# A hybrid encoder layer on eight cores: the first products run in rounds with the w_ada pieces, pool groups alternate with other products, and x of later tiles comes in by channel

## The chip, the cores and the metric

The kernel runs on the 8 NeuronCores of one Trainium2 chip. Each core takes one of the 8 batch elements and all weights, so no core waits for another. The metric is the device time of the slowest core, in microseconds. On each core TensorE (PE) multiplies matrices, VectorE (DVE) and ScalarE (ACT) work element by element and empty PSUM, GpSimd (POOL) does the small root computations and issues the transfers that cast float32 to bfloat16, and SyncE (SP) issues the other transfers.

## The reference

For one core, x is 4096 x 1024, float32, and c one row of 1024.

```
mod = silu(c) @ w_ada + b_ada;  shift, scale, gate = split(mod, 3)
h = rmsnorm(x, g_norm) * (1 + scale) + shift
pv, pg, q, k, v, gg, a_low, mg_pool, mg_gla = split(h @ w_in)
pooled = trailing mean of pv over 2, 4, 8, 16 tokens (one window per 256 channels) - pv
y_pool = (pooled @ w_pool_group) * pool_scale * silu(pg)
log_a  = log_sigmoid(a_low @ w_alpha_up + b_alpha) / 16
o      = gated linear attention(q, k, v, log_a), 4 heads, state carried along the sequence
y_gla  = rmsnorm(o, g_gla_head) * silu(gg)
merged = sigmoid(mg_pool) * (y_pool @ w_pool_out) + sigmoid(mg_gla) * (y_gla @ w_gla_out)
out    = rmsnorm(x + gate * (merged @ w_out), g_final)
```

Scale and shift need a third of w_ada each, and no product with w_in can start before they are there, unless it starts channel by channel: channel block k of h (128 of the 1024 channels) needs scale and shift of that block only.

## The kernel before, in words

The sequence is cut into 8 tiles of 512 tokens. Tiles 0 and 1 (the pair) are worked together while the weights come in; tiles 2 to 7 follow one by one. Weights come as blocks of 512 output columns (128 x 4096, 1 MB in bfloat16, 2 MB as float32 in HBM). GpSimd's transfers load and cast them for the pair, in the order of the list PAIR; SP then writes each block in bfloat16 to a scratch tensor (wscr), and tiles 2 to 7 read their blocks from there, into six slots in turn (TURN, ENTER). In PAIR an entry names a block, its place in the fast memory, the step behind whose place in the program GpSimd issues the load, the product that must be done first, and the block whose copy to wscr must be done first.

One list of steps, written out by hand (`steps`, `pair_steps`, `tile_steps`), gives the order for all engines. Each engine walks through this list and does its share of every step, in order; semaphores join the engines. A step that waits on one engine holds back what stands behind it on that engine. `psum_turns` gives PSUM banks in the same order: a ring of six banks, banks 6 and 7 for the attention output O, bank 7 for the w_ada columns. A product needs its bank to have been emptied (`bank_free`).

The steps that the change and the prediction speak of:

- XL loads 128 rows of x (SP). XA computes the mean square of each row (ScalarE L690, GpSimd L1007 and L1009) and scales the rows (VectorE L811). XP transposes them on TensorE (L569), and XF applies scale and shift on the way out of PSUM, four channel blocks on VectorE (L829), four on ScalarE (L696). The result is hT, channels by tokens.
- ada: products of one column of silu(c) with w_ada (L558); mod makes scale and shift of them. gat0 and gat1 (ada 4 and 5) give gate.
- pg, pv, gg, q, k, mgp, mgg, wpo and wgo are products of 8 matmuls each (`columns`, L529), 128 channels x 512 tokens a piece; v and wo are of 16 (`rows`, L541), 128 tokens x 1024 channels.
- FM folds the pool weights into w_in's pool columns on TensorE (L599); VectorE casts the result (L841). al, up, us and ux make the decay factors: ScalarE's exponential and logarithm, VectorE's scan (L836), ScalarE's exponentials.
- pv feeds the pool chain on VectorE (L917 to L938), one chain for two products; on VectorE wgo is the merge (L959, L961); wo is evicted by VectorE (L966), and fin (ScalarE L739, GpSimd L1041 and L1043, VectorE L971) normalises its rows before ys stores them.

In the kernel before, the start runs thus: x of tile 0 and four blocks of w_ada come in (x of tile 1 waits for these four, L1070 to L1073), XA and XP for tile 0, ada 0 to 3, mod, XF; then the pool gates of tile 0 (pg), XA and XP of tile 1, FM, and the rest. All tiles take x through XA, XP and XF. At the end of the last tile the four wo are followed by the four fin.

Of the kernel before, what the change touches and what calls it, by code (L numbers as in the profile page):

```python
# [8 lines left out]
F32 = mybir.dt.float32  # L9
# [6 lines left out]
D = 1024  # L16
T = 512
# [5 lines left out]
BLOCK = {"scl0": ("w_ada", 1024), "scl1": ("w_ada", 1536), "shf0": ("w_ada", 0), "shf1": ("w_ada", 512),  # L23
         "gat0": ("w_ada", 2048), "gat1": ("w_ada", 2560),
# [13 lines left out]
PAIR = [("scl0", "s0", ("setup", 0, 0), None, None), ("scl1", "s1", ("setup", 0, 0), None, None),  # L38
# [3 lines left out]
        ("v0", "yoA", ("ada", 0, 1), None, None), ("v1", "yoB", ("ada", 0, 1), None, None),  # L42
# [23 lines left out]
TURN = (5, 0, 1, 4, 2, 3)  # L66
ENTER = {5: (("S2", 1, 3), ("m", "dS", 1, 3), None), 0: (("mgg", 1, 3), ("m", "mgg", 1, 3), "mgg0"),
         1: (("mgg", 1, 7), ("m", "mgg", 1, 7), "mgg1"), 4: (("wgo", 1, 7), ("e", "wgo", 1, 7), None),
# [53 lines left out]

def pair_steps():

    out = []
    for m, j in enumerate(POOL):
        out.append(("pg", 0, j))
        if 3 <= m < 7:
            out.append(("XA", 1, m - 3))
# [1059 lines left out]
```

## Time and profile before

| What | Value |
|---|---|
| Runs shown (us) | 1299.11, 1544.95, 1545.5 (median 1544.95) |
| Profiled execution | 1298.77 us, cores 1294.0 to 1297.2, granted clock 0.991 to 0.994 |
| Span of the slowest core | 1297.2 us |
| TensorE busy | 1226.6 us (95%) |
| VectorE, ScalarE, GpSimd busy | 664.6, 528.6 and 160.7 us |
| Moved by the DMA engines | 226.92 MB |

Busy times are shares of the whole span; a stage has to be read by itself. Matmuls overlap in the records: one of 512 columns is shown with some 0.38 us, and they follow one another faster than that. An entry "A <- B" in the list of waits means that A's engine stood idle until B released it. A stretch of the list in order of time gives start, length, engine, line and operation, the number of instructions joined, and in brackets the idle time before.

### The profile page before, as it was taken

Reading aid. Unit: us, or ns where it says so; the run is one execution under the profiler, and the core shown is the slowest. Engines: PE = TensorE matmul, PEld = TensorE weight load, DVE = VectorE, ACT = ScalarE, POOL = GpSimd, SP = SyncE. Lnnn points to the kernel's source line nnn. Section 1 sums busy time; section 2 is a strip of 40 time slices with the busy share of each in tenths; the row PEclk is TensorE's granted clock in tenths of the full one; section 3 lists DMA queues with packets and bytes.
Section 4 is the critical chain, followed back from the end, with each engine's and each line's share of the span. In section 5 each row is a group of like instructions: output and inputs, shape, how many; then the busy total and the mean of one; then the engine's idle time right before and its main releaser. Section 6 shows DMA issues by size and latency. Waiting matters only on the chain.

```text
span 1297.2 us, 19432 instructions; the slowest of 8 cores (1294.0 to 1297.2 us)
## 1 busy us (share of the span) xinstructions
PE 1226.6 (95%) x6628; PEld 599.4 (46%) x6628; DVE 664.6 (51%) x893; ACT 528.6 (41%) x1011; POOL 160.7 (12%) x295
## 2 busy tenths in 40 slices
PE   1569899999999999999999999999999999999996
PEld 1334445554444554445544455445544455444542
DVE  1147833444858244573446543583445734475335
ACT  1344146434153452536434364244525364343531
POOL 2201001111113010011101210021100111012001
PEclk9979999999999999999999999999999999999999
DMA  9999916958655663546535574366634465345531
GB/s 169 202 200 211 207 50 147 208 122 189 221 194 172 219 225 133 162 158 232 195 131 170 178 238 170 125 206 212 227 133 169 156 227 197 129 146 177 205 123 65
DMA packets 38544, 226.92 MB, mean 175 GB/s; under 512 B 4400, under 2 KB 4656, under 8 KB 17200
## 3 DMA queue, kind: packets, MB, share of 16 engines
q1 hardware_dynamic: 34272, 197.70, 44.5%
q0 software_dynamic: 4176, 27.99, 14.1%
q8 instruction: 55, 0.90, 0.3%
q14 instruction: 41, 0.34, 0.1%
HBM read 215.90 MB, written 37.75 MB: 196 GB/s over the span
## 4 chain that ended last, share of the span: by engine, by line
PE 84%; DVE 7%; DMA 5%; issue 2%; ACT 1%; POOL 0%; DVEq 0%; SPq 0%; POOLq 0%; ACTq 0%
PE ps L529 61%; PE ps L541 15%; DMA arena<-w_blk 3%; DVE arena L917 2%; DMA arena<-x 2%; PE ps L653 1%; PE ps L639 1%; PE ps L646 1%; PE ps L640 1%; DVE arena L959 1%; PE ps L569 1%; DVE arena L966 1%; DVE arena L922 1%; PE ps L618 1%; PE ps L599 1%
## 5 line engine op out<-in xcount | busy, mean ns | idle before, releaser
L529 PE MATMUL ps<-arena 128*128 128x512 bf16 x4096 | 900.1, 380 | 10.2 <-DMA arena<-w_blk 6.4
L529 PEld LDWEIGHTS ps<-arena 128*128 128x128 bf16 x4096 | 398.9, 98 | 481.5 <-issue 16.4
L541 PE MATMUL ps<-arena 128*128 128x512 bf16 x1024 | 227.7, 379 | 5.5 <-DVE arena L966 4.7
L541 PEld LDWEIGHTS ps<-arena 128*128 128x128 bf16 x1024 | 98.5, 98 | 126.5 <-issue 13.5
L917 DVE TENSOR_TENSOR arena<-arena 128x1024 f32<-128x1024 f32 (+3 forms) x80 | 98.8, 1235 | 50.3 <-ACT arena L771 43.0
L727 ACT CAST arena<-ps 128x1024 bf16<-128x1024 f32 x32 | 32.4, 1013 | 139.5 <-PE ps L541 139.5
L811 DVE TENSOR_SCALAR arena<-arena 128x1024 bf16<-128x1024 f32 x32 | 24.1, 753 | 125.5 <-POOL arena L1009 125.5
L884 DVE SCALAR_TENSOR_TENSOR arena<-arena,ps 128x256 f32<-128x256 f32 x128 | 53.0, 476 | 53.9 <-PE ps L646 53.9
L944 DVE TENSOR_TENSOR arena<-ps,arena 128x512 bf16<-128x512 f32 x64 | 44.1, 689 | 66.5 <-PE ps L529 66.2
L971 DVE SCALAR_TENSOR_TENSOR arena<-arena 128x1024 f32<-128x1024 f32 x32 | 40.7, 1278 | 63.2 <-POOL arena L1043 63.2
L966 DVE TENSOR_TENSOR arena<-ps,arena 128x1024 f32<-128x1024 f32 x32 | 39.0, 1219 | 63.2 <-PE ps L541 63.2
L756 ACT ACTIVATE arena<-ps 128x256 bf16<-128x256 f32 x128 | 47.4, 384 | 57.7 <-PE ps L640 57.7
L783 ACT ACTIVATE arena<-ps 128x512 bf16<-128x512 f32 x64 | 38.1, 597 | 75.4 <-PE ps L529 75.2
L1036 POOL COPY arena<-arena 128x32 f32<-128x32 f32 x32 | 21.0, 655 | 367.2 <-ACT arena L771 367.2
L771 ACT COPY arena<-ps 128x512 f32<-128x512 f32 x64 | 36.4, 590 | 70.5 <-PE ps L529 44.1
L759 ACT ACTIVATE arena<-arena 128x256 bf16<-128x256 f32 x128 | 54.5, 496 | 21.7 <-DVE arena L884 21.7
L959 DVE TENSOR_TENSOR arena<-ps,arena 128x512 f32<-128x512 f32 x64 | 44.1, 689 | 34.8 <-PE ps L529 24.4
L780 ACT ACTIVATE arena<-ps 128x512 bf16<-128x512 f32 x64 | 37.3, 596 | 59.8 <-PE ps L529 59.3
L900 DVE TENSOR_TENSOR arena<-ps,arena 128x1024 bf16<-128x1024 bf16 x32 | 22.0, 687 | 69.6 <-PE ps L653 67.8
L777 ACT ACTIVATE arena<-ps 128x512 bf16<-128x512 f32 x64 | 37.6, 600 | 43.1 <-PE ps L529 42.3
L746 ACT ACTIVATE arena<-ps 128x512 bf16<-128x512 f32 x64 | 36.8, 591 | 36.1 <-PE ps L529 35.6
L938 DVE SCALAR_TENSOR_TENSOR arena<-arena 128x512 bf16<-128x512 f32 x64 | 45.6, 752 | 5.5 <-DVE arena L922 4.8
(93 smaller groups left out, 930.5 us busy)
## 6 DMA issues: line engine op xcount, KB each, us to landing
arena<-wscr SPq DMA_DIRECT2D x120, 1024.0 KB, 6.8
arena<-x SPq DMA_DIRECT2D x64, 512.0 KB, 8.0
arena<-w_blk POOLq DMA_DIRECT2D x26, 1024.0 KB, 17.7
wscr<-arena SPq DMA_DIRECT2D x20, 1024.0 KB, 12.4
y<-arena SPq DMA_DIRECT2D x32, 512.0 KB, 8.1
arena<-w_pool_group POOLq DMA_DIRECT2D x1, 512.0 KB, 32.0
arena<-g_final SPq DMA_DIRECT2D x1, 512.0 KB, 36.8
arena<-w_alpha_up POOLq DMA_DIRECT2D x1, 128.0 KB, 27.3
```

The lines of the kernel that those rows point to most:

```text
L529: r = eng.matmul(pb, lhsT=sl[:, k, c0:c0 + 128], rhs=rhs[:, k, :], start=(k == 0), stop=(k == 7))
L541: r = eng.matmul(pp[:, cb * 512:(cb + 1) * 512], lhsT=lhs[:, k, s * 128:(s + 1) * 128], rhs=sl[cb][:, k, :], start=(k == 0), stop=(k == 7))
L756: eng.activation(out=junk[:, hs], in_=pO[:, hs], func=AF.Square, accum_out=stat[:, c:c + 1]).then_inc(S["o_sq"], 1)
L759: eng.activation(out=S_bf[:, h, :], in_=A_f[:, h, :], func=AF.Copy, scale=decay[ti % 2][:, h, i:i + 1]).then_inc(S["s_bf"], 1)
L783: eng.activation(out=ypool[o][:, i, :], in_=ps1("mgg", ti, i), func=AF.Sigmoid).then_inc(S["e_mgg"], 1)
L884: r = eng.scalar_tensor_tensor(out=A_f[:, h, :], in0=A_f[:, h, :], scalar=dec[:, h:h + 1], in1=pD[:, h * 256:(h + 1) * 256], op0=ALU.mult, ...
L917: eng.tensor_tensor(out=dst[:, :, lo:528], in0=src[:, :, lo:528], in1=src[:, :, lo - m:528 - m], op=ALU.add).then_inc(S["p_add"], 1)
L938: r = eng.scalar_tensor_tensor(out=ypool[o][:, c, :], in0=out[:, dc, 16:528], scalar=cols[:, 32 + c:33 + c], in1=ypool[o][:, c, :], op0=AL ...
L944: eng.tensor_tensor(out=mrg[o][:, i, :], in0=ps1("wpo", ti, i), in1=mrg[o][:, i, :], op=ALU.mult).then_inc(S["e_wpo"], 1)
L959: eng.tensor_tensor(out=tmpG[i % 2], in0=ps1("wgo", ti, i), in1=ypool[o][:, i, :], op=ALU.mult).then_inc(S["w_tmp"], 1)
L966: eng.tensor_tensor(out=yy, in0=ps1("wo", ti, i, 2), in1=yy, op=ALU.add).then_inc(S["e_wo"], 1)
L971: eng.scalar_tensor_tensor(out=yy, in0=yy, scalar=stat[:, 36 + i:37 + i], in1=gfin_bc, op0=ALU.mult, op1=ALU.mult).then_inc(S["f_out"], 1)
```

## The change

Four things are changed together.

- **The start.** Scale and shift come as eight pieces (w_mod, 128 columns of each, 1 MB as float32) behind pg1 on GpSimd's queue, all issued at once (AL). x of both tiles is loaded at once, and both tiles go through XA and XP; the transposes are copied raw to hT (XR). Then a round for each channel block i: the products of the next piece (ada), scale and shift of block i (mod), XF of block i in place (VectorE for tile 0, ScalarE for tile 1), and one matmul with channel block i for each of six pool gate products (pgk, the list EARLY), which so grow over eight rounds in six banks. GpSimd issues pg0's load, and all loads behind it, after the sixth piece's products.
- **The pair.** The remaining pool gates and FM follow; then every two pv are followed by v or gg products of tile 0. q and k of tile 0 come after that. Places, conditions and the order of loads change with it. The attention steps stand six filling products apart instead of seven.
- **x of tiles 2 to 7.** The host also gives x by channel (xT). The rows are loaded for their mean square only (XL, XA). The roots of a tile go through a 32 x 32 turn on VectorE and four small stores to DRAM (XW) and come back as one row on all partitions (XB). xT comes in four buffers (XT), VectorE multiplies each channel block by the row, and ScalarE applies scale and shift (XG): four blocks at filling product 24, four at 29. XP and XF are gone for these tiles.
- **Banks and end.** Every second wo takes banks 6 and 7. In the last tile two fin and ys stand between the wo.

The core of the diff:

```
+EARLY = [(0, 6), (0, 7), (0, 4), (0, 5), (1, 6), (1, 7)]
+PAIR = [("pg1", "s0", ("setup", 0, 0), None, None), ("pg0", "s1", ("ada", 0, 5), ("ada", 0, 5), None),
+        ("pvT1", "vt0", ("ada", 0, 5), None, None), ("pvT0", "q0", ("ada", 0, 5), None, None),
+        ("v0", "yoA", ("ada", 0, 5), None, None), ("v1", "yoB", ("ada", 0, 5), None, None),
+        ("gg0", "s0", ("pg", 1, 5), ("pg", 1, 5), "pg1"), ("gg1", "s1", ("pg", 1, 1), ("pg", 1, 1), "pg0"),
+        ("gat0", "q1", ("FM", 0, 3), ("FM", 0, 15), None), ("gat1", "m0", ("FM", 0, 3), ("FM", 0, 15), None),
+        ("q", "s2", ("pv", 1, 5), ("pv", 1, 5), "pv1"), ("k", "s3", ("pv", 1, 1), ("pv", 1, 1), "pv0"),
...
 def pair_steps():
+    out = [("pg",) + e for e in EARLY] + [("pg", 1, 4), ("pg", 1, 5), ("pg", 0, 2), ("pg", 0, 3), ("pg", 0, 0), ("pg", 0, 1), ("al", 0, 0)]
+    out += [("pg", 1, 2), ("pg", 1, 3), ("up", 0, 0), ("pg", 1, 0), ("pg", 1, 1), ("us", 0, 0), ("FM", 0, 0), ("ux", 0, 0)]
+    out += [("FM", 0, n) for n in range(1, 4)]
+    more = [[], [("v", 0, 0)], [("v", 0, 1)], [("v", 0, 2)], [("v", 0, 3)], [("gg", 0, 0), ("gg", 0, 1)], [("gg", 0, 2), ("gg", 0, 3)],
+            [("gg", 0, j) for j in range(4, 8)]]
+    for n in range(8):
+        out += [("pv", n // 4, POOL[2 * (n % 4)]), ("pv", n // 4, POOL[2 * (n % 4) + 1])] + more[n]
+    out += [("q", 0, h) for h in range(4)] + [("v", 1, 0), ("v", 1, 1)] + [("k", 0, h) for h in range(4)]
+    out += [("v", 1, 2), ("kTp", 0, 0), ("kTp", 0, 1), ("al", 1, 0), ("ada", 0, 8), ("ada", 0, 9), ("gcol", 0, 0), ("up", 1, 0), ("v", 1, 3), ("us", 1, 0)]
+    out += [("S1", 0, 0), ("gg", 1, 0), ("ux", 1, 0)] + [("gg", 1, j) for j in range(1, 4)]
+    out += [("q", 1, h) for h in range(4)] + [("k", 1, h) for h in range(4)]
...
 def tile_steps(ti, NT):
+        if nxt and f in (3, 6, 10, 13):
...
+        if nxt and f == 15:
+            out.append(("XW", ti + 1, 0))
+        if nxt and f == 4:
+            out += [("XT", ti + 1, k) for k in range(4)]
+        if nxt and f == 19:
+            out.append(("XB", ti + 1, 0))
+        if nxt and f == 24:
+            out += [("XG", ti + 1, 0)] + [("XT", ti + 1, k) for k in range(4, 8)]
...
         if nxt and f == 29:
-            out += [("XP", ti + 1, s) for s in range(NSUB)] + [("XF", ti + 1, 0)]
+            out.append(("XG", ti + 1, 1))
...
-        out += [("wo", ti, s) for s in range(NSUB)]
+        out += [("wo", ti, 0), ("wo", ti, 1), ("fin", ti, 0), ("ys", ti, 0), ("wo", ti, 2), ("fin", ti, 1), ("ys", ti, 1), ("wo", ti, 3)]
...
 def steps(NT):
+    out = [("setup", 0, 0)] + [("AL", 0, j) for j in range(8)] + [("XL", ti, s) for ti in range(2) for s in range(NSUB)]
+    for ti in range(2):
+        for s in range(NSUB):
+            out += [("XA", ti, s), ("XP", ti, s)]
+        out.append(("XR", ti, 0))
+    out.append(("ada", 0, 0))
+    for j in range(8):
+        if j < 7:
+            out.append(("ada", 0, j + 1))
+        out += [("mod", 0, j), ("XF", 0, j), ("pgk", 0, j)]
...
+        elif kind == "wo" and i % 2:
+            b0 = 6
...
         def tensor(eng):
...
+                elif step == "pgk":
+                    sl = block_in("pg1", 0)
+                    w.wait_ge(S["x_hT"], i + 1)
+                    w.wait_ge(S["x_hTa"], i + 1)
+                    for t2, j in EARLY:
+                        if i == 0:
+                            bank_free("pg", t2, j)
+                        r = eng.matmul(ps1("pg", t2, j), lhsT=sl[:, i, (j % 4) * 128:(j % 4 + 1) * 128], rhs=hT[t2][:, i, :], start=(i == 0), stop=(i == 7))
...
         def scalar(eng):
...
+                elif step == "XG":
+                    for k in range(4 * i, 4 * i + 4):
+                        w.wait_ge(S["x_mul"], 8 * (ti - 2) + k + 1)
+                        r = eng.activation(out=hTt[:, k, :], in_=xch[k % 4], func=AF.Identity, scale=g1_col[:, k:k + 1], bias=mod[:, 2 * k + 1:2 * k + 2])
...
         def vector(eng):
...
+                elif step == "XG":
+                    w.wait_ge(S["d_rb"], 16 * (ti - 1))
+                    for k in range(4 * i, 4 * i + 4):
+                        w.wait_ge(S["d_xc%d" % (k % 4)], 16 * (2 * (ti - 2) + k // 4 + 1))
+                        eng.tensor_tensor(out=xch[k % 4], in0=xch[k % 4], in1=rs_b, op=ALU.mult).then_inc(S["x_mul"], 1)
...
         def sync(eng):
...
+                elif step == "XW":
+                    w.wait_ge(S["x_turn"], ti - 1)
+                    w.wait_ge(S["d_rb"], 16 * (ti - 3))
+                    rows_ = rscr[ti % 2].rearrange("(s q) -> s q", q=128)
+                    for b in range(4):
+                        eng.dma_start(out=rows_[:, 32 * b:32 * b + 32], in_=rst[32 * b:32 * b + 4, :]).then_inc(S["d_rw"], 16)
+                elif step == "XB":
+                    w.wait_ge(S["d_rw"], 64 * (ti - 1))
+                    w.wait_ge(S["x_mul"], 8 * (ti - 2))
+                    eng.dma_start(out=rs_b, in_=rscr[ti % 2:ti % 2 + 1, :].to_broadcast([128, T])).then_inc(S["d_rb"], 16)
+                elif step == "XT":
+                    if i < 4:
+                        w.wait_ge(S["e_q"], done("q", ti - 1, 3))
+                    else:
+                        w.wait_ge(S["x_hTa"], 8 * (ti - 1) + i - 3)
+                    eng.dma_start(out=xch[i % 4], in_=dr["xT"][ti, :, i * T:(i + 1) * T]).then_inc(S["d_xc%d" % (i % 4)], 16)
```

## Rows read from the trace of the kernel before

**Rows 1.** The page, the span in 40 slices: TensorE's busy tenths, DMA's.
```profile
PE   1569899999999999999999999999999999999996
...
DMA  9999916958655663546535574366634465345531
```

**Rows 2.** TensorE's waits: who for whom; us in total, times, longest.
```profile
PE ps L569 <- DVE arena L811: 28.5, 5, 10.7
...
PE ps L541 <- DVE arena L966: 4.7, 7, 1.0
PE ps L529 <- DVE arena L862: 3.3, 1, 3.3
```

**Rows 3.** The start in order of time.
```profile
25.73 1.06 ACT L690 ACTIVATE arena<-arena 128x1024 bf16<-128x1024 f32 x1 [6.84 <-DMA arena<-x]
...
28.99 1.01 PE L569 MATMUL ps<-arena 128*128 128x128 bf16 x8 [6.97 <-DVE arena L811]
...
46.70 8.38 PE L529 MATMUL ps<-arena 128*128 128x512 bf16 x32 [6.20 <-DMA arena<-w_blk]
...
115.03 3.62 PE L541 MATMUL ps<-arena 128*128 128x512 bf16 x16
...
142.66 1.74 PE L558 MATMUL ps<-arena 128*128 128x1 bf16 x64
...
163.25 3.62 PE L541 MATMUL ps<-arena 128*128 128x512 bf16 x16
```

**Rows 4.** The queues from 6 to 8 us: packets, MB, share of 16 engines.
```profile
q0 software_dynamic: 1, 0.01, 3.5%
```

**Rows 5.** The queues from 10 to 20 us (q0 GpSimd's, q1 SP's).
```profile
q0 software_dynamic: 165, 1.22, 82.1%
q1 hardware_dynamic: 165, 0.61, 20.4%
```

**Rows 6.** The queues from 100 to 120 us, GpSimd's.
```profile
q0 software_dynamic: 290, 2.11, 73.8%
```

**Rows 7.** The queues over the whole span, from the page.
```profile
q1 hardware_dynamic: 34272, 197.70, 44.5%
q0 software_dynamic: 4176, 27.99, 14.1%
```

**Rows 8.** Line L992, GpSimd's block loads: issue to landing.
```profile
DMA to landing us min/median/max: 9.2/17.7/86.9
```

**Rows 9.** Busy time by stretch: span, engines, granted clock, DMA share, GB/s.
```profile
70.00:80.00 10.00, 4.48 (x19) 2.78 (x20) 2.77 (x4) 1.17 (x3) 0.00 (x0) 0.50 0.99 211
```

**Rows 10.** Groups by line and shape: count, busy us, mean ns, idle before.
```profile
L696 ACT ACTIVATE arena<-ps,arena 128x512 bf16<-128x512 bf16 x32 | 22.3, 777 | 40.3 <-PE ps L569 26.0 <-DVE arena L819 14.3
...
L961 DVE TENSOR_TENSOR arena<-arena 128x512 bf16<-128x512 f32 x64 | 44.3, 692 | 7.0 <-DVE arena L959 0.5
...
L836 DVE TENSOR_TENSOR_SCAN arena<-arena 128x512 f32<-128x512 bf16 x32 | 36.5, 1202 | 14.6 <-ACT arena L711 14.6
...
L841 DVE CAST arena<-ps 128x512 bf16<-128x512 f32 x16 | 10.2, 685 | 13.9 <-PE ps L599 13.9
```

**Rows 11.** The chain that ended last, from the tiles: start, us, what.
```profile
383.13 41.44 PE ps L529 x192
...
650.69 1.79 PE ps L569 x32
```

**Rows 12.** Busy time by stretch, where XP and XF stand in a tile.
```profile
800.00:808.00 8.00, 8.00 (x68) 4.75 (x66) 2.59 (x5) 5.00 (x8) 0.00 (x0) 1.00 0.35 133
```

**Rows 13.** Line L1112, SP's block loads from wscr: issue to landing.
```profile
DMA to landing us min/median/max: 5.6/6.8/16.6
```

**Rows 14.** The end in order of time.
```profile
1286.94 0.55 POOL L1043 TENSOR_TENSOR arena<-arena 128x1 f32<-128x1 f32 x1
...
1291.07 1.40 POOL L1043 TENSOR_TENSOR arena<-arena 128x1 f32<-128x1 f32 x1
...
1292.58 1.28 DVE L971 SCALAR_TENSOR_TENSOR arena<-arena 128x1024 f32<-128x1024 f32 x1 [0.51 <-POOL arena L1043]
```

More of the change, by code:

```diff
@@ L145, in pair_steps @@
     for f, st in enumerate(fill):
-        if f % 7 == 0 and f < 56:
-            n = f // 7
+        if f % 6 == 0 and f < 48:
+            n = f // 6
             out.append(("S2", n // 4, n % 4))
@@ L184, in pair_steps @@
         if j == 4:
-            out += [("XP", 2, s) for s in range(NSUB)] + [("XF", 2, 0)]
+            out.append(("XG", 2, 1))
     out += [("wo", 0, 0), ("wo", 0, 1), ("al", 2, 0), ("wo", 0, 2), ("up", 2, 0), ("wo", 0, 3), ("us", 2, 0)]
@@ L237, in tile_steps @@
             out += [("oTp", ti, s), ("yg", ti, s)]
-        if nxt and f in (4, 10, 15, 22):
-            s = (4, 10, 15, 22).index(f)
+        if nxt and f in (3, 6, 10, 13):
+            s = (3, 6, 10, 13).index(f)
             out.append(("XA", ti + 1, s))
@@ L263, in steps @@
         out += tile_steps(ti, NT)
-    for s in range(NSUB):
-        out += [("fin", NT - 1, s), ("ys", NT - 1, s)]
+    out += [("fin", NT - 1, 2), ("ys", NT - 1, 2), ("fin", NT - 1, 3), ("ys", NT - 1, 3)]
     behind = {}
@@ L329, in psum_turns @@
                 take("XPa", ti, 0)
+        elif step == "pgk":
+            if i == 0:
+                for t2, j in EARLY:
+                    take("pg", t2, j)
+        elif step == "pg" and (ti, i) in EARLY:
+            pass
         elif step == "FM":
@@ L354, in build_nc @@
     scr = nc.dram_tensor("wscr", [len(USE), 128, 8 * 512], BF16, kind="Internal").ap()
+    rscr = nc.dram_tensor("rscr", [2, T], F32, kind="Internal").ap()
     order = steps(NT)
@@ L384, in build_nc @@
         g1_col = A.new([128, 8], F32)
-        shift_col = A.new([128, 8], F32)
+        mod = A.new([128, 16], F32)
         gate_col = A.new([128, 8], F32)
@@ L398, in build_nc @@
         xt = [A.new([128, D], F32) for _ in range(2)]
+        rsx = A.new([128, 2, 32], F32)
+        rst = A.new([128, 32], F32)
+        rs_b = A.new([128, T], F32)
         junk = A.new([128, D], BF16)
@@ L435, in build_nc @@
         hn = [A.view(offG + 2048 * i, [128, D], BF16) for i in range(4)]
+        xch = [A.view(offG + 2048 * i, [128, T], F32) for i in range(4)]
         gate_bc = A.view(offQ, [128, D], F32)
@@ L438, in build_nc @@
         on = [A.view(offG + 12288 + 2048 * i, [128, D], BF16) for i in range(2)]
-        slots = [A.new([128, 8, 512], BF16) for _ in range(4)]
+        offSlot = A.alloc(32 * 1024)
+        slots = [A.view(offSlot + 8192 * i, [128, 8, 512], BF16) for i in range(4)]
         slots += [A.view(o, [128, 8, 512], BF16) for o in (offYP1, offQ1)]
@@ L450, in build_nc @@
         diag = A.view(offG + 8192, [128, 8, 128], F32)
+        adab = [A.view(o + 4096 * i, [128, 8, 256], BF16) for o in (offY, offYP1, offSlot + 16384, offSlot + 24576) for i in range(2)]
         wT = [A.view(o, [128, 4, D], BF16) for o in (offQ, offV)]
@@ L807, in vector @@
                     w.wait_ge(S["k_const"], 1)
-                elif step == "XA":
+                elif step == "XA" and ti < 2:
                     w.wait_ge(S["x_rs"], n + 1)
@@ L811, in vector @@
                     eng.tensor_scalar(out=hn[i], in0=x_of(n)[0], scalar1=stat[:, 2 + n % 2:3 + n % 2], scalar2=None, op0=ALU.mult).then_inc(S["x_hn"], 1)
+                elif step == "XR":
+                    w.wait_ge(S["m_XP"], 4 * (ti + 1))
+                    eng.tensor_copy(out=hTt[:, 0:4, :].rearrange("p k t -> p (k t)"), in_=ps_bf("XPd", ti, 0, 2)).then_inc(S["x_raw"], 1)
                 elif step == "mod":
-                    w.wait_ge(S["m_ada"], 4)
-                    pa = ps1("ada", 0, 0)
@@ L985, in gpsimd @@
                                       channel_multiplier=-1).then_inc(S["k_fill"], 1)
+                elif step == "AL":
+                    eng.dma_start(out=adab[i].rearrange("p k n -> p (k n)"), in_=dr["w_mod"][i]).then_inc(S["d_ad%d" % i], 16)
                 elif step == "load" and ti == 0:
@@ L1163, in make_in_maps @@
     as_cols = lambda a: np.asarray(a, dtype=np.float32).reshape(-1, 128).T
+    ada = w["w_ada"][:, :2 * D].reshape(8, 128, 2, 8, 128)
     pad16 = lambda a, axis: np.concatenate([a, np.zeros_like(a)], axis=axis)
```

190 lines of the change are left out of this document (103 added, 87 removed), and 16 rows, old and new, of the table PAIR.

## The prediction

> **What bounds the kernel now.** I read the slices first. TensorE stands at nine tenths or more from the fourth slice on and at one, five and six tenths in the first three, while the DMA engines are full until about 160 us [rows 1]. So there are two regimes: a start that lives on transfers, and after it a TensorE that hardly stops. The list of TensorE's waits says the same [rows 2]: 28.5 us for normalised x (L811; five waits, the four of tile 0 and one of tile 1), 3.3 us once for VectorE's q, and 4.7 us in seven waits of the last product (wo) for its own eviction L966. Then I read the start in order of time [rows 3]: dense products begin at 46.70, v of tile 0 at 115.03, and at 163.25 the gate, pool, q and k products of tile 0 and the gate and pool products of tile 1 are behind TensorE. Last, the queues tell who gets the DMA engines [rows 4 to 8].
>
> The sum is made against the profiled execution, 1298.77 us (span 1297.2). It stands with the lowest of the three runs shown, 1299.11; their median, 1544.95, is 19% above it. The forecast is for executions like the profiled one.
>
> **The start, step by step.** While both queues have work, they alternate packet by packet: 165 packets each from 10 to 20 us, SP's at 0.20 us (20.4% of 160 engine-us over 165), GpSimd's at 0.80 [rows 5]. Over the run a 1 MB block costs 14.1% of 1297.2 over 26.7 blocks, 6.85 us of all 16 engines [rows 7]. GpSimd's queue moved its first packet just before 8 us [rows 4].
>
> *x of tile 1 no longer waits.* Eight x transfers (1.58 us of engine time each) now share with pg1 and the eight pieces. In the kernel before, the fourth landed at 25.73 [rows 3], so 17.7 us at a fifth is 2.3 transfers, and 1.7 were in at 8 us. With pg1 (8.6 us, to 16.6) 1.1 more come in. A piece's packet is half a block's, about 0.43 us, so x has 0.2/(0.2+0.43), 31%: the other 5.2 take 26 us. **The last x lands at about 42.6**; the last piece at 8 + 34.3 + 9.9 (x) + 3.1 (pg1's copy) = 55.
>
> *The new products stand behind that x.* On TensorE the transposes of both tiles come before the first w_ada product. From landing to the end of the transposes was 4.3 us (25.73 to 30.0) [rows 3]: 46.8. Behind them come the raw copies of 2048 columns (I take 2 us; four of L841's 512-column casts would be 2.8) and the first scaling (0.78 on ScalarE, behind two small instructions of VectorE) [rows 10]: the first of the 48 early products at about 49.8. A dense product takes 41.44/192, 0.216 us [rows 11]. A round is then six of them (1.3 us) and the next piece's 16 small ones (1.74/4, 0.44 [rows 3]); the scaling hides beside it. The early products end near 65, so most of them run after their pieces landed, not beside them.
>
> *The clock in these rounds.* After 6.2 us without work 32 products took 8.38 us, where 32 of 0.216 are 6.9; in the stretch 70 to 80 us, where TensorE worked 4.5 of 10 us, the granted clock was 0.50, that is 1.2 GHz [rows 3, 9]. I take one such slow beginning, 1.5 us, because the rounds leave no pause; the bounds are 0 and, with all 48 at twice 0.216, 10 us.
> The Trainium skill (TensorE: Matmul & The Clock Gate, section "HAM oscillation — how this bites in real kernels") says that short groups with a transfer's wait between them run at half clock every time. The trace shows it for single groups (the 8.38 us). By that the sum would be 1285, the rival below.
>
> *pg0's load waits for the sixth piece's product,* which comes at about 58.3. GpSimd's other work up to there is over; behind this wait stand all later loads. A block alone lands 9.2 us after its issue [rows 8]: pg0 at 68. **Between 55 and 61 the DMA engines have nothing to do**, and all that follows shifts. wal, wup, wpg and pg0's copy take 8 us, pvT1 lands at 83, pvT0 with g_final's rows at 91.4. From 100 to 120 us GpSimd's queue moved 2.11 MB, 9.9 us for a block, since copies to wscr alternate with it [rows 6]: v1 lands at 111.
>
> *TensorE meanwhile:* 10 more gate groups (1.73 each), al and up to 84; the folding then waits for VectorE, whose four scans (1.2 each) now stand ahead of all 16 casts (0.69) [rows 10], and ends near 98 (the scans can start only behind ScalarE's work on up, near 86); two pool pairs to 105. Then it waits for v1 until 111. This is what is late next: the waits for x turn into a later start and this wait. From v on there are 28 groups of 1.73, 48.3 us: q begins at 159.3 (its block lands at about 158). That is the work that stood at 163.25 before but for gate's 1.74 us [rows 3]: 2.2 us won. The wait of 3.3 on VectorE is in it, since the pool pairs now alternate with v and gg. Against it I take 1.5 us near q of tile 1, where ScalarE's exponentials stand ahead of three gate evictions (bounds 0 and the 3.3 just named). **Start: -1**, between +8 (x only with the last piece, at 55: 12 us later, less the slack) and -8 (loads without the gap).
>
> **The tiles.** *Six transposed inputs go:* 32 transposes in 1.79 us each time [rows 11], on TensorE's own line: **-10.8**. *wo in other banks:* the seven waits go, **-4.7**; bounds 0 and 4.7, and I take it all since odd ones use the pair of banks that O left long before.
>
> *x as channels costs TensorE nothing as long as it stays covered.* VectorE loses four scalings and four evictions and gets eight multiplications of about 0.69 (L961's kind) and a small turn; ScalarE gets four more scalings of 0.78. From 800 to 808 us VectorE worked 2.59 us and ScalarE 5.00, and TensorE all of it [rows 10, 12]. The order is tight, though: root values to DRAM, back as rows, four multiplications, ScalarE, four more transfers, four multiplications, and then the merge (wgo), where VectorE has two instructions of 0.69 in every 1.73 us. The last four multiplications must end before the first merge eviction, five products after their place; with 2.8 us of work and the second transfers landing some 6 us after issue I count 2 to 3 us to spare. On SP, XB's wait for the four small stores holds up later weight loads, by a landing or so; these are issued five blocks (20 products, 34 us) ahead and land in 6.8 at the median, 16.6 at most [rows 13]. The added 12.6 MB are 6% of what the two queues moved [rows 7], and the engines stand at about two thirds there [rows 1]. I take 0; bounds 0 and what the slow rival gives.
>
> **The end.** The last scaling began at 1292.58; three other scalings had stood ahead of it, and beside them GpSimd's root for the last rows took 1.40 us where the one before took 0.55 [rows 14]. With two of them moved ahead, that root is short and the last scaling starts near 1291.1: **-1.5**; bounds 0 and 2.5.
>
> Sum: 1298.8 - 1 - 10.8 - 4.7 - 1.5 = 1280.8; forecast **1280**, by itself 1273 to 1288.
>
> **Rivals.**
> *The loads don't break off* (0.18). If x gets more than 31%, the rounds follow the pieces and the sixth product is done by 49; pg0 then follows the last piece without the gap. Worth the gap, 6.5 us: 1273. For it: until 8 us GpSimd's queue moved next to nothing [rows 4], so x has a lead that I know only through the fourth landing. Against it: the equal packet counts.
> *Half clock in all rounds* (0.13). 8.7 us more, of which five eighths reach pg0's load and so v1: 5.4 us, 1285. For it: the 0.50 above; against it: no waits once x is there.
> *The channels come late* (0.11), the one that ends on the other side. Place: the second four transfers, issued only after ScalarE has used the first four. Price: past the 2 to 3 us to spare, each microsecond goes through the merge, which can't catch up, to wo, in each of six tiles. It decides from about 6 us of lateness on (3 + 18/6), a landing 12 us after issue: 1300; at the slowest block's 16.6 us [rows 13] it would be 1322. Against it: 6.8 is usual, and from 800 to 808 the DMA engines were a third busy [rows 12].
> That the products don't run beside the pieces, as the change says they do, is already in the forecast (0.58).
>
> **How the numbers follow.** The range leaves out the late channels and the ends of the rest: 1267 to 1297. Faster by over 2% means below 1272.8: half of the first rival and the forecast's lower end, 0.16. Slower by over 2% (above 1324.7) needs channels worse than the slowest block: 0.04. Within 2%, about what a measurement tells from no change: 0.80.
>
> **What would show it.** In the profile after: last x at 42 to 43, first early product near 50, pg0's issue near 58, a wait of TensorE for w_blk before v near 105 to 111, q near 159, transposes of x in the start alone, no wait of wo for L966, a last scaling 1.5 us earlier. A wait of wo for the merge in every tile would be the channels; an early product before 45 would speak for the first rival. The forecast is wrong if VectorE, not the loads, holds the pool products.

## The result and the profile after

The changed kernel takes **1282.14 us** (median of five runs, lowest 1280.38). It stands to the kernel before as **0.9868, 95% interval 0.9844 to 0.9892**; this ratio leaves out the runs in which the clock of one die was lowered, which the medians hold, and is the number to go by. The time lies 2 us above the forecast and inside its range. The direction is another matter: 1.3% is five times the interval's half-width of 0.24%, so the change made the kernel faster, where the forecast put 0.80 on no change.

The profiled execution has a span of 1280.6 us on its slowest core, core 5. On its page [rows 1, 7]:

```profile
PE   1588999999999999999999999999999999999997
...
DMA  9799935949965676447644576355754575445531
...
q1 hardware_dynamic: 42240, 211.87, 47.2%
q0 software_dynamic: 4752, 27.99, 14.2%
```

A slice is 32 us. TensorE's third is at 8 in place of 6 and its fourth at 8 in place of 9, and the DMA engines, full in their second slice before, are at 7 there. TensorE's waits [rows 2]: who for whom, us in total, times, longest.

```profile
PE ps L628 <- DVE arena L879: 39.0, 8, 11.4
PE ps L582 <- DMA arena<-w_blk: 3.7, 1, 3.7
...
PE ps L570 <- DMA arena<-w_blk: 2.0, 2, 1.2
```

The waits for the wo eviction and for VectorE's q are gone. L628, the transposes of x, now holds all eight of the start; L582 is v's, and its wait for v1 is new. The start in order of time [rows 3], with the last x, the first early product, pg0's issue, v of tile 0, q, and v of tile 1:

```profile
42.81 1.06 ACT L749 ACTIVATE arena<-arena 128x1024 bf16<-128x1024 f32 x1 [4.34 <-DMA arena<-x]
...
50.20 2.72 PE L615 MATMUL ps<-arena 128*128 128x512 bf16 x6 [2.28 <-ACT arena L758]
...
59.45 0.63 POOL L1076 DMA_DIRECT2D arena<-w_blk  x1 [14.39 <-PE ps L604]
...
111.04 5.30 PE L582 MATMUL ps<-arena 128*128 128x512 bf16 x16 [3.67 <-DMA arena<-w_blk]
...
162.01 7.07 PE L570 MATMUL ps<-arena 128*128 128x512 bf16 x32 [0.78 <-DMA arena<-w_blk]
...
190.83 5.24 PE L582 MATMUL ps<-arena 128*128 128x512 bf16 x16
```

The 16 products at 111.04 and at 190.83 take 5.30 and 5.24 us where 16 others take 3.62. The windows show that the granted clock had fallen there (0.55 and 0.50), and show the gap in the loads (busy time of the engines, granted clock, DMA share, GB/s):

```profile
55.00:60.00 5.00, 5.00 (x67) 2.93 (x66) 2.20 (x9) 2.09 (x3) 0.55 (x1) 1.00 0.01 1
...
112.00:114.00 2.00, 2.00 (x7) 0.69 (x5) 1.75 (x3) 0.00 (x0) 0.21 (x1) 0.55 1.07 229
...
192.00:194.00 2.00, 2.00 (x6) 0.76 (x5) 0.00 (x0) 2.00 (x4) 0.00 (x0) 0.50 0.00 0
```

From 55 to 60 us the DMA engines moved 1 GB/s. On core 5 the last of the loads queued behind this gap, v1, landed at 110.7 us. To see what a tile takes, follow one small product that stands once in each: al of tiles 2, 3 and 7. Before:

```profile
359.59 0.61 PE L579 MATMUL ps<-arena 128*32 128x512 bf16 x8
...
518.58 0.62 PE L579 MATMUL ps<-arena 128*32 128x512 bf16 x8
...
1123.30 0.62 PE L579 MATMUL ps<-arena 128*32 128x512 bf16 x8
```

and after, on core 5:

```profile
360.07 0.62 PE L638 MATMUL ps<-arena 128*32 128x512 bf16 x8
...
515.47 0.61 PE L638 MATMUL ps<-arena 128*32 128x512 bf16 x8
...
1109.31 0.61 PE L638 MATMUL ps<-arena 128*32 128x512 bf16 x8
```

At tile 2 nothing is won (+0.5 us), though one tile's transposes are already gone there. From tile 3 to 7 a tile takes (1109.31 - 515.47)/4 = 148.46 us in place of 151.18. **All of the gain on the slowest core comes from the tiles and the end.** The end [rows 14]:

```profile
1275.61 0.55 POOL L1132 TENSOR_TENSOR arena<-arena 128x1 f32<-128x1 f32 x1
```
```profile
1276.26 1.28 DVE L1053 SCALAR_TENSOR_TENSOR arena<-arena 128x1024 f32<-128x1024 f32 x1 [1.37 <-POOL arena L1132]
```

The last root is 0.55 in place of 1.40, the last scaling 16.3 us earlier.

One reading was not foreseen. The cores, all of 1294.0 to 1297.2 before, now part:

```profile
core 4: 1269.0 us, clock 0.995
core 5: 1280.6 us, clock 0.993
```

In each pair of neighbours (0 and 1, 2 and 3, ...) one core falls behind the other, and the tiles take 148.46 us on both. Core 4 begins v of tile 0 without a wait and at full clock, where core 5 began at 111.04:

```profile
102.65 3.61 PE L582 MATMUL ps<-arena 128*128 128x512 bf16 x16
```

At al of tile 1 they are at 176.15 and 187.17. On core 4 the start did gain: al of tile 2 stands at 348.47, and stood at 358.58 before. The metric is the slowest core, so what the start does on the core of a pair that comes second is what counts.

The experiments were timed in four groups, each beside the kernel before, whose median there was 1299.3, 1297.5, 1296.9 and 1297.2 us. Times of different groups are compared by their ratios to it; 0.001 is 1.3 us. The edits are given in short form.

### The profile page after: what moved, and what is told of

Its sections match the earlier page's. It is cut to its first block, busy times and chain, and to the rows that moved or that the text cites. A ratio compares the mean times of both kernels' runs of the same rounds, so it can differ in the third digit from the quotient of the medians.

```text
span 1280.6 us, 19308 instructions; the slowest of 8 cores (1269.0 to 1280.6 us)
## 1 busy us (share of the span) xinstructions
PE 1219.1 (95%) x6436; PEld 590.2 (46%) x6436; DVE 669.9 (52%) x915; ACT 551.5 (43%) x1039; POOL 157.6 (12%) x299
## 4 chain that ended last, share of the span: by engine, by line
PE 86%; DMA 10%; DVE 1%; ACT 1%; issue 1%; SPq 1%; POOL 0%; DVEq 0%; POOLq 0%; ACTq 0%
PE ps L570 61%; PE ps L582 17%; DMA arena<-w_blk 5%; DMA arena<-x 4%; PE ps L712 1%; PE ps L705 1%; PE ps L698 1%; PE ps L699 1%; PE ps L615 1%; PE ps L677 1%; PE ps L686 1%; PE ps L646 0%; DVE arena L1041 0%; DVE arena L1043 0%; SPq L1162 0%
## 5 line engine op out<-in xcount | busy, mean ns | idle before, releaser
L570 PE MATMUL ps<-arena 128*128 128x512 bf16 x4048 | 884.4, 379 | 2.0 <-DMA arena<-w_blk 2.0
L582 PE MATMUL ps<-arena 128*128 128x512 bf16 x1024 | 230.9, 383 | 4.2 <-DMA arena<-w_blk 3.7
L582 PEld LDWEIGHTS ps<-arena 128*128 128x128 bf16 x1024 | 99.7, 99 | 126.5 <-issue 13.9
L847 ACT ACTIVATE arena<-ps 128x512 bf16<-128x512 f32 x64 | 37.0, 594 | 54.9 <-PE ps L570 54.4
L850 ACT ACTIVATE arena<-ps 128x512 bf16<-128x512 f32 x64 | 36.0, 593 | 50.3 <-PE ps L570 50.3
L918 DVE TENSOR_TENSOR_SCAN arena<-arena 128x512 f32<-128x512 bf16 x32 | 36.5, 1204 | 31.3 <-ACT arena L778 31.3
L844 ACT ACTIVATE arena<-ps 128x512 bf16<-128x512 f32 x64 | 37.0, 602 | 36.6 <-PE ps L570 35.4
L813 ACT ACTIVATE arena<-ps 128x512 bf16<-128x512 f32 x64 | 36.8, 590 | 34.2 <-PE ps L570 33.7
## 6 DMA issues: line engine op xcount, KB each, us to landing
wscr<-arena SPq DMA_DIRECT2D x20, 1024.0 KB, 14.8
```

The costliest lines, as they stand in the source:

```text
L570: r = eng.matmul(pb, lhsT=sl[:, k, c0:c0 + 128], rhs=rhs[:, k, :], start=(k == 0), stop=(k == 7))
L582: r = eng.matmul(pp[:, cb * 512:(cb + 1) * 512], lhsT=lhs[:, k, s * 128:(s + 1) * 128], rhs=sl[cb][:, k, :], start=(k == 0), stop=(k == 7))
```

## The experiments

**The gap in the loads: e1_loads_early**

```
-("pg0", "s1", ("ada", 0, 5), ("ada", 0, 5), None)     # and pvT1, pvT0, v0, v1
+("pg0", "s1", ("XR", 1, 0), None, None)               # issued behind the last x
```

> The five weight blocks behind pg1 (pg0, pvT1, pvT0, v0, v1) are issued by GpSimd as soon as the last x of tile 1 is normalized (about 44 us), no longer behind the product with the sixth piece of w_ada (59.4 us in the changed kernel). Theory A: on the slowest cores the start is set by that gap in the loads; then pg0 lands near 62 instead of 68, v1 near 105 instead of 111, the first product of v starts near 106 instead of 111.0 without the wait of 3.67 us and without the slow clock behind it (16 products in 3.6 us instead of 5.3), and the waits of pg and q for weights (1.2, 0.8) go: 1282 - 7.5 = 1274.6 us, and the cores that were 11 us faster gain little, so that the spans of the cores draw together (1266 to 1273). Theory B: the loads are held by the HBM traffic of the two cores of a pair, or VectorE's folding is the bound: v1 lands no earlier than 109 and the time stays within 2 us of 1282.

1274.64 us, ratio 0.9810 (0.9791 to 0.9829), spans 1269.4 to 1273.2. On core 5 the DMA engines are at 0.97 in the stretch that was empty, and v starts 5.5 us earlier, without a wait and at full clock:

```profile
55.00:60.00 5.00, 5.00 (x66) 2.85 (x65) 1.84 (x9) 1.70 (x3) 0.00 (x0) 1.00 0.97 143
```
```profile
105.52 3.62 PE L582 MATMUL ps<-arena 128*128 128x512 bf16 x16
```

Theory A holds in place and size: the cores that were ahead gained nothing, the slowest 7 us. On core 5 v1 landed at 100.5 us, 10.2 earlier than in the changed kernel; v came only 5.5 earlier, so something else holds it now (e7 below). The gap is what parted the cores: without it they lie together. In the changed kernel core 4 issued pg0 at 57.30 and had it by 66.4 us (when its copy was issued), core 5 issued it at 59.45 and had it by 69.9. From there on the DMA engines were full on both, and core 4 moved more. The stretch from 65 to 100 us on core 4, then on core 5:

```profile
65.00:100.00 35.00, 30.79 (x166) 16.44 (x168) 14.12 (x20) 19.86 (x25) 2.33 (x5) 0.90 1.02 193
65.00:100.00 35.00, 28.99 (x156) 14.99 (x155) 12.17 (x17) 20.85 (x27) 1.06 (x2) 0.90 1.01 176
```

v1 landed at 102.2 and 110.7: a lead of 2.2 us at the issue of pg0 had become 8.5. In all sixteen pairs of the profiled runs with this start (the changed kernel, e3, e4, e5) the core that issued pg0 later, by 0.3 to 3.2 us, had it 2.3 to 5.5 us later; which core of the pair it was changed from run to run. The order can turn over behind pg0: of cores 0 and 1 of the changed kernel, core 0 was first to issue, and v1 landed at 107.3 and 107.0. With all loads queued early every core has started v by 105.6.

**What x of tile 1 is worth: e2_x1_behind_pieces**

```
+if ti == 1: wait for d_ad0 ... d_ad7     # ahead of SP's x of tile 1
```

> The four transfers of x of tile 1 wait until all eight pieces of w_ada have landed (about 55 us), as they waited for w_ada in the kernel before; nothing else changes. Theory A (x of tile 1 gates the rounds of the early products, and the sixth round's piece gates the loads of weights, one for one): last x lands near 62 instead of 42.6, the first early product starts near 69 instead of 50.2, pg0 lands near 86 instead of 68 and v1 near 128 instead of 111; what follows v moves with it by some 17 us less the 6 us of the rounds' pacing by the pieces: 1282 + 11 to 17 = 1293 to 1299 us. Theory B (the rounds are paced by the pieces and TensorE catches up while the weights land): within 3 us of 1282.

1295.16 us, ratio 0.9972 (0.9961 to 0.9984): 13.5 us slower than the changed kernel. The first early product moves to 63.82 and v on the slowest core to

```profile
125.06 5.30 PE L582 MATMUL ps<-arena 128*128 128x512 bf16 x16 [3.82 <-DMA arena<-w_blk]
```

13.6 and 14.0 us later. The chain x, rounds, sixth piece, pg0, v1 passes a delay on one for one. Theory A, at its lower end: the rounds' pacing by the pieces gives nothing back. With x of tile 1 held until the pieces are in, the other parts together are worth 0.3%.

**wo's banks: e3_wo_own_ring**

```
-elif kind == "wo" and i % 2:
-    b0 = 6
```

> The second output block of wo is put back in the ring of six banks, where it was before; nothing else changes. The forecast's term: seven waits of 0.67 us for the wo evictions, 4.7 us in all, five or six of them in tiles 2 to 7. Theory A (the term holds): the wait of PE for the wo eviction is back with 4 to 5 us, the period of a tile goes from 148.46 to about 149.1, time 1282 + 4 = 1286 us. Theory B (the wait only hid another and something else shortened the tiles): no such wait or another in its place, 1282 +- 1 us.

1287.70 us, ratio 0.9912 (0.9895 to 0.9929): 5.7 us slower. TensorE's waits for the wo eviction and the merge are back,

```profile
PE ps L580 <- DVE arena L1046: 4.1, 6, 0.7
...
PE ps L580 <- DVE arena L1041: 1.9, 2, 1.4
```

and a tile takes (1116.33 - 519.11)/4 = 149.30 us:

```profile
519.11 0.62 PE L636 MATMUL ps<-arena 128*32 128x512 bf16 x8
...
1116.33 0.62 PE L636 MATMUL ps<-arena 128*32 128x512 bf16 x8
```

The term holds: 0.84 us a tile, 5.0 us over six. The rest of the 5.7 lies within the scatter of the start.

**Late channels: e4_channels_late**

```
-f == 24: XG(0), XT 4 to 7          f == 29: XG(1)
+f == 29: XG(0), XT 4 to 7          behind the second wgo: XG(1)
```

> In tiles 2 to 6 the two halves of the channels' scaling (and the transfers of x as channels between them) stand some 8 us later in the order: the first behind the 30th filling product in place of the 25th, the second behind the second wgo product in place of the 30th filling product. In the changed kernel the merge products' evictions had 4.0 us to spare behind them on VectorE. Theory A (the prediction's reading: each microsecond that VectorE is late goes through the merge, which cannot catch up, to the end of the tile): 8.6 - 4.0 = 4.6 us in each of five tiles, 1282 + 23 = 1305 us. Theory B (merge evictions are shorter than the products that feed them, so VectorE catches up within the eight of a tile): under 1 us a tile, 1282 to 1287 us.

1283.97 us, ratio 0.9882 (0.9865 to 0.9899): 1.8 us slower, which the intervals don't tell from nothing, where the prediction's reading asked for 23. VectorE on core 4:

```profile
793.39 0.69 DVE L1044 TENSOR_TENSOR arena<-arena 128x512 bf16<-128x512 f32 x1
794.00 2.49 DVE L914 TENSOR_TENSOR arena<-arena 128x512 f32<-128x512 f32 x4
796.41 0.69 DVE L1042 TENSOR_TENSOR arena<-ps,arena 128x512 f32<-128x512 f32 x1
...
797.81 0.68 DVE L1042 TENSOR_TENSOR arena<-ps,arena 128x512 f32<-128x512 f32 x1
```

The four multiplications stand in the middle of the merge, and behind them a merge comes every 1.40 us (796.41 to 797.81) instead of every 1.73: a third of a microsecond is caught up with each. Left over at wo are six waits, 2.4 us in all on the slowest core, and a tile takes 149.06 us there and 148.94 on core 4, half a microsecond more than 148.46. Theory B. With the 4.0 us that VectorE idles ahead of the merge in the changed kernel, the place of the channels is not tight.

**The transposes alone: e5_transposes_back**

```
+if kind == "gg" and ti >= 2 and j < 4:      # 32 a tile, results unused
+    eight transposes into the bank, ahead of the product
```

> The changed kernel with 32 transposes put back on TensorE in each of tiles 2 to 7 (eight ahead of each of the first four products of gg, into the bank that the product then overwrites; their results are not used). The forecast's term: 1.79 us of TensorE for the transposes of a tile. Theory A (the transposes that the channels took away were all on the path): the period of a tile goes from 148.46 to about 150.25, time 1282 + 6 x 1.79 = 1293 us. Theory B (part of the gain of the tiles came from what the transposes had set free on VectorE and ScalarE, or TensorE has room for them): clearly under 10 us, period under 149.8.

1288.69 us, ratio 0.9935 (0.9913 to 0.9956). On core 5:

```profile
509.86 0.61 PE L641 MATMUL ps<-arena 128*32 128x512 bf16 x8
...
1110.86 0.62 PE L641 MATMUL ps<-arena 128*32 128x512 bf16 x8
```

That is 150.25 us a tile, 1.79 more, to the hundredth. The total rose by 8.7 us and not by 10.7. The start, the same program, scatters: in the profiled execution al of tile 2 stands at 352.71 on this core, where it was 360.07. That scatter goes with the parting of the cores.

**The order of the pool pairs: e6_pools_together** (on e1)

```
-out += [pool pair n] + more[n]
+out += [all eight pool pairs], then all of more (v, gg)
```

> e1_loads_early with the eight pairs of pool products of the pair of tiles again one behind the other, and the products of v and gg behind them, as in the kernel before; nothing else changes. Theory A (the alternation is what took TensorE's wait of 3.3 us for the pool's buffers away): such a wait is back, on VectorE's chain of some 5 to 8 us a pool group against 6.9 us of TensorE a pair of products; with the two longest groups of tile 1 behind those of tile 0 3 to 8 us are lost, 1274.6 + 3 to 8 = 1278 to 1283 us. Theory B (the evictions and VectorE keep up in either order): 1274.6 +- 1.5.

1286.32 us, ratio 0.9915 (0.9897 to 0.9933): 13.6 us slower than e1, more than either theory gave. TensorE waits for ScalarE's evictions of the pool products (L840) and, behind those, of v (L796):

```profile
PE ps L584 <- ACT arena L840: 4.7, 1, 4.7
...
PE ps L572 <- ACT arena L840: 2.2, 1, 2.2
PE ps L584 <- ACT arena L796: 2.0, 1, 2.0
```

ScalarE's evictions were late because they waited in their turn for VectorE's pool chain (L1017 and L1006), from 100 to 155 us:

```profile
ACT arena L840 <- DVE arena L1017: 19.7, 4, 6.4
```

TensorE's three waits are 8.9 us; the products behind them ran slow (5.80 us for 16 after the 4.7 us, 5.30 and 8.75 for 16 and 32 after the other two), which adds 5.5. Theory A, at twice its price: once the loads are early, the pool chain on VectorE is hidden by the alternation alone.

**The folding: e7_al_up_early** (on e1)

```
-pg0 2,3  pg0 0,1  al  pg1 2,3  up  pg1 0,1  us  FM
+pg0 2,3  al  pg0 0,1  up  pg1 2,3  pg1 0,1  us  FM
```

(pg0 and pg1 are here the gate products of tile 0 and of tile 1.)

> e1_loads_early with al and up of tile 0 two gate products earlier in the order, so that ScalarE's exponentials and VectorE's scans (4.57 us) are done before the first folded block is cast. Theory A (with the gap in the loads gone, the folding's casts on VectorE, behind the scans, set the start): folding ends near 94.5 in place of 98.6 on every core and the first product of v starts 4 us earlier, 1274.6 - 4 = 1270.6 us. Theory B (the landing of v1 sets it again as soon as the folding is faster): the wait of that product for v1 is back on the slowest core, 1273 to 1274.6 us, and the spans of the cores drift apart again.

1268.81 us, **ratio 0.9783 (0.9768 to 0.9798)**, spans 1263.9 to 1267.4: the fastest of all. On the slowest core:

```profile
81.36 4.57 DVE L918 TENSOR_TENSOR_SCAN arena<-arena 128x512 f32<-128x512 bf16 x4 [19.60 <-ACT arena L778]
85.85 9.63 DVE L923 CAST arena<-ps 128x512 bf16<-128x512 f32 x16
```
```profile
99.66 3.61 PE L582 MATMUL ps<-arena 128*128 128x512 bf16 x16
```

The scans begin at 81.36 instead of 86.83 (the slowest core of e1), v at 99.66. No product waits for v1 on any core, but it lands only 0.3 to 3.6 us ahead of its product, at 94.9 to 99.5. Theory A: once the gap is closed, VectorE's scans and casts set the start. By the ratios it is 3.5 us, by the medians 5.8; the 4 us expected lie between.

**The copies: e8_copies_behind_v1** (on e7)

```
+if name in ("pg0", "pg1"): wait for v1      # ahead of the copy to the scratch
```

> e7_al_up_early with the two copies of pg1 and pg0 to the scratch in DRAM (1 MB each, issued at 18.4 and 63.8 us in e1_loads_early) held until v1 has landed. Theory A (the loads up to v1 share the DMA engines, busy throughout, with these copies): v1 lands some 5 to 7 us earlier, no product of v waits for it on any core, the folding alone sets the start: first product of v near 101.5, 1270.5 us or less, cores within 3 us of each other. Theory B (copies and loads do not hinder each other): as e7_al_up_early within 1 us.

1271.65 us, ratio 0.9801 (0.9784 to 0.9819), 2.3 us slower than e7 by the ratios. On core 7 v1 had landed by 86.13, the issue of the released copies, and v started at 97.30; but gg0, gg1 and q were queued behind the copies:

```profile
149.57 9.99 PE L570 MATMUL ps<-arena 128*128 128x512 bf16 x32 [3.75 <-DMA arena<-w_blk]
```

Theory A fails in the time: the wait moved to q. Its mechanism holds. From issue to landing the loads of v0 and v1 took, on core 7 in e7 and then in e8 (shortest, median, longest; v1 is the longest):

```profile
DMA to landing us min/median/max: 44.6/48.3/51.9
```
```profile
DMA to landing us min/median/max: 34.7/37.5/40.3
```

With its issue at 47.6 and 45.8, v1 landed at 99.5 and at 86.1; on all cores it landed at 94.9 to 99.5 in e7 and at 85.1 to 86.7 in e8, 9 to 14 us earlier. So the copies do hold the loads up. That v starts no earlier for it (97.3 to 100.0, in e7 97.5 to 100.2) fits what e7 showed: VectorE's casts set it.

**Four tries at what was left** (e9 and e12 on e7, e10 on e9, e11 on e10)

```
e9   kTp  al  v(1,3)  up  us ... gg 0 to 3 of tile 1  ada 8, 9
e10  + copy of pg1 only after pg0 has landed
e11  + pieces of w_ada issued behind x 4, 5 and 6 in place of ahead of all x
e12  al  v(1,2)  up  kTp  v(1,3)  us  ada 8, 9
```

> e7_al_up_early with the 64 one-column products for gate (ada 8 and 9) moved from between al and up of tile 1 to behind the fourth gg product of tile 1, and the last product of v of tile 1 put between al and up. Theory A (al, the one-column products, a wait of 0.45 us and up lower the granted clock, so that up and the 16 products behind them took 1.62 + 4.75 us in e7_al_up_early in place of 1.03 + 3.62): the wait and 1.7 us of slow clock go, 1268.8 - 2.1 = 1266.7 us. Theory B (the one-column products draw the clock down wherever they stand, or the later scans of tile 1 make a new wait): within 1 us of 1268.8, with the slow products now behind the gg products.

> e9_ada_away with the copy of pg1 to the scratch in DRAM (1 MB, issued at 18.2 us in e7_al_up_early, beside x and the pieces) held until pg0 has landed (about 60 us). Theory A (the transfers up to the last x share the DMA engines; in e8_copies_behind_v1 the early products ended 2.3 us sooner, and v1 landed by 86.1 us, 11 us before its first use): last x 2.3 us sooner, everything behind it too, no wait for v1 or q: 1266.7 - 2.2 = 1264.5 us. Theory B (the delayed copy delays gg0, gg1 and q behind it, as in e8_copies_behind_v1, where q cost 3.75 us plus a slow clock on the slowest core): 1267 us or more.

> e10_pg1_copy_held with the pieces of w_ada issued behind the first x of tile 1 instead of ahead of all x: pieces 0 and 1 after the fourth x is normalized, 2 and 3 after the fifth, 4 to 7 after the sixth. Theory A (the start is limited by the last x, which shares the queues with the pieces): last x lands near 30 in place of some 39.5, the rounds of early products begin near 37 but are paced by the pieces, whose last lands near 52 as before; early products end near 55 in place of 61, 1264.5 - 3 to 6 = 1259 to 1262 us, with v1 the next to be late. Theory B (the loads bind: every byte up to v1 must pass in any order): 1264.5 +- 1, with a wait of v for v1.

> e7_al_up_early with al of tile 1 ahead of the third product of v of tile 1, up directly behind that product, then kTp, the last product of v, and the one-column products (ada 8 and 9) behind it. What e9_ada_away lost is thought to be ScalarE's exponentials of tile 1, pushed 3 us back by the product of v ahead of up, so that the gates' evictions were late (TensorE's wait for them 3.1 us in place of 1.5, and 40 products behind it in 10.48 us in place of 8.65). Theory A (that is what was lost, and a slow clock comes behind a wait of TensorE, not behind one-column products): up starts about 1 us earlier than in e7_al_up_early, no wait between al and up, up and 16 products of v in 1.03 + 3.62 us, the wait for the gates' evictions at most 1.5 us: 1268.8 - 2 = 1267 us. Theory B (the one-column products with the small products around them draw the clock down): the products behind ada 8 and 9 take half as long again, 1268.8 +- 1 us.

None gained on e7: 1272.90 (0.9816, 0.9801 to 0.9830), 1272.08 (0.9811, 0.9797 to 0.9826), 1276.00 (0.9841, 0.9825 to 0.9857) and 1269.68 us (0.9786, 0.9773 to 0.9800). In e9, on its slowest core:

```profile
186.28 1.74 PE L604 MATMUL ps<-arena 128*128 128x1 bf16 x64
187.88 1.89 PE L570 MATMUL ps<-arena 128*128 128x512 bf16 x8
...
196.82 10.48 PE L570 MATMUL ps<-arena 128*128 128x512 bf16 x40 [3.12 <-ACT arena L813]
```

The eight products behind the one-column ones run at full clock (1.89); the 40 behind a wait of 3.12 us for the late gates' evictions do not (10.48, in e7 8.79). The new wait is what theory B names second; its first half, the one-column products, falls. But the time, 4 us above e7, lies outside both theories. e10 measures the same as e9: the held copy is worth nothing that shows. In e11 the early products ended 7.9 us sooner (55.7 against 63.6 in e10), as theory A has it, and more than all of it came back as a wait for v1, so that the time lies above both theories:

```profile
102.36 6.53 PE L583 MATMUL ps<-arena 128*128 128x512 bf16 x16 [7.04 <-DMA arena<-w_blk]
```

In e12 the waits for L813 and between al and up were gone, and on core 5 nothing ran slow, but a wait of 1.53 us for ScalarE's exponentials stood in their place. The time fits theory B and its mechanism does not, since the 96 products behind the one-column ones took 20.88 us, full clock. That e9's loss is ScalarE's lateness fits this, but what else e12 traded was not separated.

## Why the prediction was right in time and wrong in direction

Two steps failed: the chances that were drawn from the sum, and in the sum the term of the start.

**The chances: "How the numbers follow".** The sum came to 1280.8, and its own range, 1273 to 1288, lies wholly below 1298.8. Each term of the tiles was read from repeating rows. Then the text took 2% as "about what a measurement tells from no change" and put 0.80 on that band. The comparison tells 0.24%: eight of the ten runs of the kernel before in the first group lie within 1.4 us of each other (1298.39 to 1299.75). A forecast of -1.4% with a range that leaves no change out is a forecast of faster; with 0.11 for the late channels and a little for the range's upper end off, some 0.85 belonged there.

**The start: -1 forecast, 2.3 us lost.** At al of tile 2 core 5 stands at +0.5 with one tile's transposes (1.79) already gone: the start and the pair's part lost 2.3, so 3.3 us are missing against the forecast. The times of the chain were right: last x 42.81 (42.6), first early product 50.20 (49.8), pg0's issue 59.45 (58.3), the empty stretch at 55 to 60 (55 to 61), v at 111.04 (111). What was wrong is the step behind v, "28 groups of 1.73, 48.3 us: q begins at 159.3". q began at 162.01, 2.7 us later: the wait for v1 was priced at itself, but the 16 products behind it took 5.30 us, 1.7 more than at full clock, and q's own weights were waited for 0.8. The kernel before had shown such a price, behind its wait for VectorE's q on core 5:

```profile
158.12 5.30 PE L529 MATMUL ps<-arena 128*128 128x512 bf16 x16 [3.33 <-DVE arena L862]
```

Behind q the 1.5 taken for ScalarE's exponentials is about what was lost, but on this core for another reason: a wait of 0.45 and the slow products at 190.83 (1.6). The late gate evictions (L813) cost their 1.5 us on cores 1, 2, 4 and 7. That the slowest of eight cores would pay for v1, and others not, could not be read from the kernel before, whose cores agreed.

**The sum.** It came out within 2 us in part by luck. The tiles and the end gave 18.9 us where 17.0 were forecast, which hides over half of the 3.3 that the start missed. Tile 2 alone is 3.6 us shorter; why it gave 0.9 more than the later ones was not followed up.

**The bounds of the start.** "+8 (x only with the last piece ... less the slack)" was mis-sized: it lies 9 above the forecast's -1, and e2 measured 13.5 above the changed kernel; there is no slack, because the loads hang on the rounds. "-8 (loads without the gap)" and the first rival's 6.5 us were right: e1 gave 7.5.

**The clock in the rounds.** Two slow rounds, 2.72 and 1.93 us where the later ones are 1.46: 1.7 us for the 1.5 taken. By the Trainium skill (TensorE: Matmul & The Clock Gate, section "HAM oscillation — how this bites in real kernels") short groups with a wait between them stay at half clock. The rounds had no wait above 0.3 us between them and ran at full clock from the third on, so its condition did not arise and the second rival falls; the single long wait ahead of v did bring the slow products (5.30 us), as the rule has it.

**The transposes: -10.8.** Shown by e5, 1.79 us a tile. **wo: -4.7.** Shown by e3, 0.84 a tile, 5.0 us in six; a little under-sized, since part of it stood as a wait for the merge. Together they are 2.63 of the 2.72 us that a tile lost, which leaves 0.1 for everything else that changed in the tiles. **The end: -1.5** as forecast: the last product is 14.8 us earlier, the last scaling 16.3; this is read from the trace and was not tried by itself.

**The channels.** Costing them at nothing was right. The rival's reading of VectorE was wrong: "each microsecond goes through the merge, which can't catch up". The slack is 4.0 us (2 to 3 forecast), the idle time ahead of the first merge eviction behind the last four multiplications,

```profile
794.18 2.48 DVE L913 TENSOR_TENSOR arena<-arena 128x512 f32<-128x512 f32 x4
800.69 0.69 DVE L1041 TENSOR_TENSOR arena<-ps,arena 128x512 f32<-128x512 f32 x1 [4.02 <-PE ps L570]
```

and the merge does catch up. The two instructions of 0.69 in every 1.73 us [rows 10] already said that 0.34 us a merge are free. By these figures a landing of 12 us, 6 late, would be caught up (4.0 and seven times 0.33), so 1300 was out of reach there; one of 16.6 us would leave an estimated 4 us a tile, some 1305 and not 1322. No run tried late landings. The DMA engines stood at 0.53 from 380 to 1260 us before, half and not the "two thirds" that were read.

**What was late next** was named rightly (v1), but one step short: behind the gap stood VectorE's scans and casts, which the sum had as the folding that "ends near 98", and e7 shows that they set the start once the gap is closed.

## What to carry to other kernels

State the direction from the sum's own range against the scatter of the runs, not against a round band. When a load is held by a wait on a product, look for the stretch in which the DMA engines will be empty, and ask whether the place that it fills is free earlier: here it was, and moving the issue gave 7.5 us for five entries of one list. Price a wait of TensorE with the slow products that may follow it, and look for such a wait in the trace at hand. A kernel on several cores whose loads start at slightly different times can part into winners and losers, and the slowest sets the time.

## What the runs showed of the hardware

A wait of TensorE can cost more than itself: the granted clock falls towards 0.5, and the products behind run slow. Over all fourteen traces, eight cores each, from 98 to 240 us and ahead of products of 512 columns, all 32 waits of 3.3 us and more were followed by slow products (the next 16, or 32, took 1.3 to 2.9 us longer; behind 7.04 us 6.53 in place of 3.62). Of 57 waits between 1.6 and 3.2 us 25 were, and of 55 between 1.0 and 1.5 us one (e12, core 0: granted clock 0.50). The length alone does not decide: behind the same wait of 3.12 us for the gate evictions the products ran slow on seven cores of eight in e9, on all in e10 and on two in e11. The stretch of transposes, one-column and small products ahead of 190.83 lowered the clock on some cores and runs and not on others (in e7 up and 16 products took 1.62 and 4.75 us on core 7, 1.02 and 3.62 on core 3); what decides that stays open.

Two neighbouring cores part when one begins its loads 2 us before the other: with the DMA engines full on both, 193 against 176 GB/s from 65 to 100 us, and a lead of 2.2 us at the issue of pg0 had become 8.5 when v1 landed. Why the rates part was not tried, and in one pair the lead was gone by then; that queuing the loads early removes the parting is shown by e1.

Copies from the fast memory to DRAM hold up the loads beside them: with two of 1 MB put off, v1 landed 9 to 14 us earlier (e8 against e7).
